# Eight modulation tiles move from the selections to the mixers, four in each of two layers

## The diff under test

Layer 0 takes tiles 0 to 3 of its `w_mod_2` beside the mixers (16 tiles there, once 12), and its selection keeps 14 (once 18). Layer 1 takes tiles 0 to 5 (14 beside the mixers, once 10), and its selection keeps 12 (once 16). TensorE takes four halves at the start of the mixers (once two), then two and three in turn after the levels (once two), and the remaining halves behind the last products as before: eight in layer 0 (once six), four in layer 1 (once two). As the tiles of one layer now differ in the number of their conditions, each kind has its own strip of columns, and a tile's place in the 32 rows is kept in a list.

```diff
-BESIDE_MIXERS = (12, 10)
-MOD_BESIDE = 2
+BESIDE_MIXERS = (16, 14)
+MOD_BESIDE = (4, 6)
...
-        n, source = modulation_tiles(
-            (w("w_ada", l), ADA_FIRST, 12),
-            (w("w_ada", 1), 0, ADA_FIRST) if l == 0 else (w("w_mod_2", 1), 0, MOD_BESIDE))
+        more = [(w("w_ada", 1), 0, ADA_FIRST)] if l == 0 else []
+        n, source = modulation_tiles((w("w_ada", l), ADA_FIRST, 12), *more,
+                                     (w("w_mod_2", l), 0, MOD_BESIDE[l]))
...
-        at = MOD_BESIDE * l
+        at = MOD_BESIDE[l]
         weights.add(f"mod{l}", 18 - at, EVEN, 512,
                     columns(w("w_mod_2", l), range(at * 512, 9216, 512)), False)
...
+        EXTRA = 4
...
-                beside.halves(pe, 0, 2)
+                beside.halves(pe, 0, EXTRA)
...
-                    beside.halves(pe, 2 + 2 * n, 4 + 2 * n)
+                    beside.halves(pe, EXTRA + 2 * n + n // 2, EXTRA + 2 * (n + 1) + (n + 1) // 2)
...
-                beside.halves(pe, 2 + 2 * NL, 4 + 2 * NL)
+                beside.halves(pe, EXTRA + 2 * NL + NL // 2, EXTRA + 2 * (NL + 1) + (NL + 1) // 2)
...
-                beside.halves(pe, 4 + 2 * NL, 2 * beside.tiles)
+                beside.halves(pe, EXTRA + 2 * (NL + 1) + (NL + 1) // 2, 2 * beside.tiles)
...
         def spread(self, dve, v):
 
-            v.link(dve.memset(self.wide, 0.0))
-            v.tick(dve.tensor_copy(self.wide[:, :, self.HOME:self.HOME + self.conditions],
-                                   cond[:, :, 0:self.conditions]))
+            for kind, (wide, k) in self.wide.items():
+                v.link(dve.memset(wide, 0.0))
+                v.tick(dve.tensor_copy(wide[:, :, self.HOME:self.HOME + k], cond[:, :, kind:kind + k]))
...
-                at = self.HOME - self.conditions * t
-                mm = strip_products(pe, 3, start, part, chunks, self.wide[:, :, at:at + STRIP], t == 0)
+                kind, column = self.each[t]
+                at = self.HOME - column
+                mm = strip_products(pe, 3, start, part, chunks,
+                                    self.wide[kind][0][:, :, at:at + STRIP], t == 0)
...
-                    at = self.conditions * (first + t) + kind
+                    at = self.each[first + t][1]
```

More of the change, by code:

```diff
@@ L1698, in _build, with __init__ @@
     class SideModulation:
[L1707 to L1714, removed]
-            self.turned = ps[:, 3, 512:512 + 4 * STRIP].rearrange("p (b n) -> p b n", n=STRIP)
-            assert self.tiles * conditions <= STRIP
+        HOME = STRIP - 2
+        def __init__(self, targets):
+            self.targets = targets
+            self.row = side[:, 4 * STRIP * KC:4 * STRIP * KC + 512]
+            self.turned = ps[:, 3, 512:512 + 4 * STRIP].rearrange("p (b n) -> p b n", n=STRIP)
+            self.wide = {}
+            self.each = []
+            column = 0
+            for n, kind, dst, _ in targets:
+                if kind not in self.wide:
+                    first = 2 * STRIP * KC * len(self.wide)
+                    self.wide[kind] = (side[:, first:first + 2 * STRIP * KC]
+                                       .rearrange("p (c n) -> p c n", c=KC), dst.shape[2])
+                for _ in range(n):
+                    self.each.append((kind, column))
+                    column += dst.shape[2]
+            self.tiles = len(self.each)
+            assert column <= STRIP and len(self.wide) <= 2
         def spread(self, dve, v):
-            v.link(dve.memset(self.wide, 0.0))
-            v.tick(dve.tensor_copy(self.wide[:, :, self.HOME:self.HOME + self.conditions],
-                                   cond[:, :, 0:self.conditions]))
+            for kind, (wide, k) in self.wide.items():
+                v.link(dve.memset(wide, 0.0))
+                v.tick(dve.tensor_copy(wide[:, :, self.HOME:self.HOME + k], cond[:, :, kind:kind + k]))
         def halves(self, pe, first, last):
@@ L3577, in _build @@
     for l in range(DEPTH):
-        begin_stretch(f"layer{l}", 11264, 4096, 1024)
+        begin_stretch(f"layer{l}", 11264, 4096, 4 * STRIP * KC + 512)
         (qa, sg, km, ia, ga, qb, kb, vb, work) = carve(
@@ L3589, in _build @@
                vcol[:, 0, V_BADA + 48 * l + at:V_BADA + 48 * (l + 1)])
+        kept = 4 * MOD_BESIDE[l]
+        targets = [own, (MOD_BESIDE[l], 1, modcol[:, l, 0:kept], vcol[:, 1 + l, V_BMOD:V_BMOD + kept])]
         if l == 0:
[L3591 to L3595, removed]
+            targets.insert(1, (ADA_FIRST, 0, adacol[:, 1, 0:at].unsqueeze(2),
+                               vcol[:, 0, V_BADA + 48:V_BADA + 48 + at]))
+        beside = SideModulation(targets)
         assert beside.tiles == BESIDE_MIXERS[l]
```

## The computation

```python
# first block, layer l: one condition, 6 * 1024 columns
mod = cond @ w_ada[l] + b_ada[l]
sh1, sc1, gt1, sh2, sc2, gt2 = jnp.split(mod, 6, axis=-1)
hm = x * (1.0 + sc1[:, None]) + sh1[:, None]
...
# second block, layer i: two conditions (tokens, context), 9 * 1024 columns
mx = (jax.nn.silu(c) @ w_mod[i] + b_mod[i]).reshape(B, N_MOD, 1, D).transpose(1, 0, 2, 3)
mz = (jax.nn.silu(c_ctx) @ w_mod[i] + b_mod[i]).reshape(N_MOD, D)
...
# PEER feed-forward: the selection and the use of its experts
v1, i1 = lax.top_k(s1, PEER_TOPK)
v2, i2 = lax.top_k(s2, PEER_TOPK)
...
top, pos = lax.top_k(cand, PEER_TOPK)
idx = jnp.take_along_axis(cand_idx, pos, axis=-1)
...
u = peer_u[ib]
act = jax.nn.gelu(jnp.einsum('btd,bthkd->bthk', hb, u), approximate=False)
return jnp.einsum('bthk,bthkd->btd', gb * act, peer_v[ib])
```

## Baseline

| | before |
|---|---|
| median of 3 runs | 3740.57 us (3716.98 to 3749.93) |
| profiled execution, its own time | 3712.12 us |
| its span | 3710.1 us |
| TensorE (PE) busy | 2865.2 us, 77% |
| VectorE (DVE) busy | 2463.3 us, 66% |
| ScalarE (ACT) busy | 1025.7 us, 28% |
| mean granted TensorE clock | 0.866 of full speed |
| read from memory | 1030.96 MB |
| `raw<-in_w_mod` loads | 72 of 1 MB |
| `raw<-in_w_ada` loads | 48 of 1 MB |

### Profiler output for the unedited kernel

The page is one execution under the profiler, slowest core; times in us unless marked ns, Lnnn a source line. Parts: engine busy times, 40 slices in busy tenths (PEclk is TensorE's granted clock), DMA queues, the critical chain, the costliest instruction groups (busy, mean ns, idle before and its releaser), DMA issues. The chain is left out here.

```text
span 3710.1 us, 41907 instructions
## 1 busy us (share of the span) xinstructions
PE 2865.2 (77%) x15588; PEld 2212.5 (60%) x15588; DVE 2463.3 (66%) x3846; ACT 1025.7 (28%) x1461; POOL 966.0 (26%) x1028
## 2 busy tenths in 40 slices
PE   6888679938479847888779821555599999999999
PEld 4668258526268315677368320111298999897797
DVE  3655966683876787646966787677655655556754
ACT  2433111010010012533110010010154454545653
POOL 0000035562554562000044556666400000000000
PEclk8999679968789968989689955777799999999999
DMA  6664889997999996653989999999655545554153
GB/s 240 225 227 154 333 342 422 421 392 261 345 379 423 422 358 238 227 195 118 401 329 423 419 376 368 376 368 371 257 183 180 169 161 170 172 186 144 61 185 128
DMA packets 225445, 1033.96 MB, mean 279 GB/s; under 512 B 29256, under 2 KB 32408, under 8 KB 167192
## 3 DMA queue, kind: packets, MB, share of 16 engines
q0 software_dynamic: 147456, 536.94, 37.0%
q1 hardware_dynamic: 77848, 495.17, 36.8%
HBM read 1030.96 MB, written 1.05 MB: 278 GB/s over the span
## 5 line engine op out<-in xcount | busy, mean ns | idle before, releaser
L276 DVE TENSOR_TENSOR w_lo<-raw,w_hi 128x1024 fp32r<-128x1024 f32 (+1 forms) x460 | 551.2, 1205 | 522.7 <-ACT w_hi L263 521.9
L2015 POOL DMA_INDIRECT arena_layer<-in_peer_u,arena_layer x512 | 481.4, 940 | 1358.0 <-DVE arena_layer L1927 813.4
L2081 DVE CUSTOM_DVE_ANT_0 arena_layer<-arena_layer,ps 128x1024 f32<-128x1024 f32 x512 | 601.7, 1218 | 110.1 <-DMA arena_layer<-in_peer_u,arena_layer 90.0
L699 PE MATMUL ps<-hT_hi,w_hi 128*128 128x256 f32 x2240 | 641.0, 286 | 38.2 <-PEq L1200 16.4
L2077 DVE SCALAR_TENSOR_TENSOR ps<-arena_layer,ps 128x1024 f32<-128x1024 f32 x428 | 551.6, 1289 | 171.8 <-DMA arena_layer<-in_peer_v,arena_layer 127.3
L263 ACT ACTIVATE w_hi<-raw 128x1024 fp32r<-128x1024 f32 (+1 forms) x460 | 478.6, 1044 | 669.2 <-PE ps L699 666.8
L699 PE MATMUL ps<-hT_lo,w_hi 128*128 128x256 f32 x2240 | 639.5, 286 | 0.0
L699 PE MATMUL ps<-hT_hi,w_lo 128*128 128x256 f32 x2240 | 639.1, 285 | 0.0
L699 PE MATMUL ps<-parts_context,raw 128*128 128x256 f32 x2496 | 570.6, 390 | 81.4 <-issue 65.3
L699 PEld LDWEIGHTS ps<-parts_context,raw 128*128 128x128 f32 x2496 | 487.1, 196 | 164.8 <-issue 97.6
L2015 POOL DMA_INDIRECT arena_layer<-in_peer_v,arena_layer x512 | 484.4, 946 | 329.9 <-DVE ps L2077 149.5
(11 more groups left out here) (389 smaller groups left out, 2801.7 us busy)
## 6 DMA issues: line engine op xcount, KB each, us to landing
raw<-in_ffn_w_gu SPq DMA_DIRECT2D x154, 1024.0 KB
raw<-in_w_mod SPq DMA_DIRECT2D x72, 1024.0 KB
raw<-in_ffn_w_down SPq DMA_DIRECT2D x70, 1024.0 KB
raw<-in_w_ada SPq DMA_DIRECT2D x48, 1024.0 KB
raw<-in_w_in SPq DMA_DIRECT2D x44, 1024.0 KB
raw<-in_conv_w_in SPq DMA_DIRECT2D x24, 1024.0 KB
raw<-in_w_o SPq DMA_DIRECT2D x8, 1024.0 KB
raw<-in_w_pq SPq DMA_DIRECT2D x8, 1024.0 KB
```

What stands on the lines that cost most here:

```text
L276: dve.tensor_tensor(self.lo[:, k, 0:n], self.raw_part(g, t, parity, k // 2, g.starts(t, k), g.starts(t, k + 1)), self.hi[:, k, 0:n].bitcas ...
L699: mm = pe.matmul(out_, stay, move, start=start and n == 0, stop=stop and n == len(combos) - 1, skip_group_check=True)
L2015: gp.indirect_dma_start(self.grow[:, slot % GR, :], None, self.tables[slot // half_way], bass.IndirectOffsetOnAxis(ap=self.index[:, k:k + ...
L2081: dve.tensor_tensor_reduce(row, row, self.tile, 1.0, 0.0, ALU.mult, ALU.add, cell).then_inc(row_used.sem, 1)
```

## Measured

The edit hardly moved the run time (+0.38%).

| | before | after |
|---|---|---|
| median of 42 runs each, in turn on the same chips | 3720.95 us | 3733.53 us |
| ratio after to before | | 1.0038, 95% interval 1.0025 to 1.0051 |
| profiled execution, its own time | 3712.12 us | 3766.2 us |
| its span | 3710.1 us | 3764.3 us |
| TensorE / VectorE / ScalarE busy | 2865.2 / 2463.3 / 1025.7 us | 2862.7 / 2461.9 / 1020.2 us |

The change makes the kernel slower by 0.38%, about 14 us (9 to 19). The work is the same: busy times and bytes hardly move. The profiled execution after is one of the longest of its kernel (median 3733.53 us), so its span must not be subtracted from the one before; it is read by stretches.

A forecast was written before the change was run, and what follows sets the result against it. It took ScalarE's exponentials to bound selection 0, VectorE selection 1 and the mixers, and TensorE's waits for halves layer 0's tail. Terms -10.4 - 0.4 + 8 + 4 gave about +1 us on 3740.57; 3739 us likeliest, range 3716 to 3760.

The forecast's parts named there:

- The gain in selection 0: End of layer 0's selection: of VectorE's 10.85 us wait behind ScalarE about 0.4 us should stay, so 10.4 us gained.
- The gain in selection 1: End of layer 1's selection: VectorE sets it, with only 0.38 us of wait, so at most 0.4 us gained.
- The third half taken after every second level: Odd mixer levels: its products, 0.96 us, stand ahead of the attention's values; with the last step about 4 us per layer.
- The last step: End of each layer's mixer levels: no slack, one more half costs 0.96 us, within about 4 us per layer.
- The tail of layer 0: Behind layer 0's last level: two halves more to wait for, 5 us, of which slower levels may hide 1 or 2.
- The tail of layer 1: Behind layer 1's last level: TensorE idles 4.00 us before its transposes, enough for two more halves.
- The slower case that it named: Both mixers: loads cannot follow five halves in two levels, every level waits 2 to 3 us; about 3785 us, chance 0.03.

## Afterwards

### Why the prediction was wrong

The prediction summed a gain of 10.8 us in the selections and a cost of 12 us in the mixers to about +1 us, and put the time at 3739 us, a touch below the 3740.57 us known then. Measured beside each other, the kernel became slower by 0.38% (0.25 to 0.51), about 14 us. The main cause: the mixers of both layers grew by 19.8 us (layer 0 from 78.9 to 91.3 us, layer 1 from 75.3, the mean of two traces, to 82.6 us), because in each layer four more tiles of 2 MB have to pass a buffer of two tiles while other work waits behind them on TensorE. With the loads beside the mixers cut to a quarter and all products kept, the mixers took 81.3 and 76.2 us. The selections gave back about 4 us in two of three traces. That the median of 3733.53 us still lies near 3739 is luck: the old kernel's median was 3740.57 us in three runs and 3720.95 us in 42.

- **The gain in selection 0, said to be 10.4 us: mis-sized, from one trace.** The mechanism was right: VectorE's wait behind ScalarE's exponentials fell to 0.38 us. But that wait is 10.85 us in one trace of the old selection and 4.65 and 4.24 us in two others, where the gain is about 4 us. With the eight tiles computed nowhere, and so no cost in the mixers, the kernel took 0.999 of the time before (0.9976 to 1.0005).
- **The gain in selection 1, at most 0.4 us: right** within what traces differ by. It took 101.20 and 100.57 us before and 100.46 us after.
- **The opening of the mixers: left out of the sum, and the largest miss.** The change takes four halves at once, which empties the buffer, and two more behind the first level's products. These had not landed, and TensorE does its work in the order of its program: the attention's sums came late, and VectorE waited 4.80 us for them in layer 0 and 3.39 us in layer 1, 0.36 and 0.35 us before. In layer 0 a lower clock adds to it: behind the waits for the two loads the sums' products took 2.79 us, and 1.86 us before. In the run with layer 1's change alone it was 6.80 us. With loads cut to a quarter it was 1.05 us in both layers. With those two halves put behind the next level's products the wait at this place went, and one of 7.77 us behind ScalarE came up a level later.
- **The third half taken after every second level, said to cost 0.96 us four times in each layer: right in kind, the count wrong.** It stands ahead of the attention's values. In layer 0 VectorE waited 0.88, 0.95 and 0.87 us for these, against nothing, nothing and 0.93 us before, which is 1.8 us more: the third wait was there before, as TensorE then ran at 1.2 GHz just ahead of it (16 instructions of the recurrence took 2.91 us, elsewhere 2.05). The last step cost nothing in layer 0, as VectorE's wait there was 3.12 us and had been 3.78 us; before, a stretch at 1.2 GHz stood ahead of it too (8 instructions in 1.91 us, 1.14 after). In layer 1 the three waits are 1.93, 1.86 and 1.34 us, against 0.82 us for the last alone in the first trace before, or 4.3 us more, but not all of it is the third half's own 0.9 us: in the first TensorE waited 0.81 us for a load, and ahead of the two others the 16 instructions took 2.99 and 2.51 us at the lower clock. With the third halves put behind the values these waits went in layer 0.
- **The tail of layer 0 (the part behind the last level), said to grow by 5 us less 1 or 2: mis-sized.** It grew from 13.0 to 19.3 us. The prediction counted two more halves to wait for. It is three more, six and not three, because the last step takes a third half as well and leaves only two ready. Three loads at the 2.48 us between landings are 7.4 us, of which 6.3 show. With loads cut to a quarter the tail took 9.8 us.
- **The tail of layer 1, said to be free: right,** 7.76 us, 8.63 before.
- **The slower case that it named, a wait for loads at every level: not seen.** Behind the opening, five halves in two levels were fed with at most one short wait (0.81 us, in layer 1).

In layer 0 the levels grew by 6.2 us: 4.4 of them are the opening, 1.8 the waits for the values, 0.8 a later wait for the attention's sums behind a stretch at 1.2 GHz, less 0.7 at the last step. With a quarter of the loads these levels still took 71.5 us, at a lower mean clock (0.93, with the change 0.95); the same levels of layer 1 took 68.4 us there at 0.98. What makes these stretches at 1.2 GHz fall where they do was not settled, nor was a run made that keeps the moved tiles but takes only two halves at the opening.

### What to carry to other kernels

Work moved off a saturated stretch gains no more than the wait that it ends there (here eight loads, some 20 us, for a wait of 4 to 11 us), and a wait at the end of two chains of nearly equal length can be 4 us in one execution and 11 us in the next: read it from more than one trace before it carries a sum. At the new place, count what the buffer can deliver at each step, above all in the first steps, and look at what stands behind a load in the program of the engine that waits for it. A load that is late there holds up all that follows; of the two orders tried here, each had such a wait at some step. And before a difference of 3 us between two stretches is put down to an edit, compare the granted clock in both.

### What the runs showed of the hardware

Leaving out three of four products in each half did not shorten it: three halves took 2.76 us with one product each (6 instructions in the trace) and 2.78 us with four each (24 instructions). The four products of a half write different strips of 32 PSUM partitions, and by these times they run side by side. The Trainium skill (TensorE: Matmul & The Clock Gate, Why this matters for your kernels) says that products with few output rows run at the same time when each output lies in its own group of 32 partitions, and the trace agrees: such a half costs TensorE the time of one product, 0.92 us (2.76 / 3), whether one strip or four are used.

One program at the same place of two layers took 71.45 us at a mean granted clock of 0.93 and 68.40 us at 0.98, with loads cut to a quarter: more stretches at 1.2 GHz, in one of which 16 instructions took 2.72 us and not 2.05, fell in the first than in the second.
